# Last branch slabs and half of W_out as unsplit float32 products, roots with a scale, the i·x product on VectorE, and a new order on every engine

## The chip, the cores and the metric

The kernel runs on all 8 cores of one Trainium2 chip, one launch, without collectives. Every core computes 128 of the 1024 output rows. The metric is the device time of the slowest core, in microseconds (us).

## The reference, cut to what matters

```python
h = rms_norm(x, pre_norm_w)                      # x: 1024 x 1024
z = h @ w_in + b_in                              # q k v f_logit gate_a x_r gate_r mg_a mg_r
y_a = forgetting_attention(q, k, v, log_sigmoid(f_logit))       # 16 heads of 64
y_a = (y_a * silu(gate_a)) @ w_branch_a
xc = causal_depthwise_conv(x_r, conv_w, conv_b)                  # 4 taps
r = sigmoid(xb @ rg_wa + rg_ba);  i = sigmoid(xb @ rg_wx + rg_bx)   # 16 blocks of 64
a = exp(-8 * r * softplus(-lam))
u = sqrt(1 - a*a) * (i * xc);  h_t = a_t * h_(t-1) + u_t
y_r = (h_t * silu(gate_r)) @ w_branch_r
m = sigmoid(mg_a) * y_a + sigmoid(mg_r) * y_r
out = x + rms_norm(m @ w_out, post_norm_w)
```

## The kernel before, in words

Core c owns rows 128c to 128c+127. Its x holds these rows last and the rows before them ahead; missing rows are padding, cut off by `valid`. Keys, values and the recurrence are computed for all 1024 positions, queries, gates and output for the own 128.

**Split products.** Nearly every large product is made in three float32r passes. An operand w is copied by ScalarE to a rounded `w_hi`, VectorE subtracts (`w_lo = w - w_hi`), and TensorE adds hi·hi, hi·lo and lo·hi into the same bank. The weights come as slabs of 128 x 1024 (512 KB), 78 of them and three narrower ones for the first values, through a ring: `w_lo_f`/`w_lo` with 6 places, `w_hi` with 5. SyncE's `load` of slab n waits until TensorE has used slab n-6 (`s_used`), ScalarE's `slab_hi` casts it, VectorE's `slab_lo` subtracts.

**Start.** For each of 8 tiles of x: `x_squares` (ScalarE, Square with an accumulated sum), `x_mean` (VectorE, sum/1024 + eps), `x_root` (ScalarE), `x_rstd` and `x_normed` (VectorE), `turn_x` (8 transposes on TensorE), `h_high` (ScalarE) and `h_low` (VectorE) to `h_hi`/`h_lo`. The row of pre_norm_w is spread over the partitions by two unsplit float32 products, `spread_pre_w` (L1935), which `x_normed(0)` waits for. `values_first` computes a quarter of V and the forget logits tile by tile.

**Middle.** For i = 0 to 7 (128 channels, 2 heads): `tile_part("xr", i)` and `tile_part("k", i)` (48 matmuls of 512 columns each), `gates(i, g)`, and a filler `chunk` (q, ga, gr, ma, mr) or `values`. `scores(u)` waits among others for `keys_other_half`, a DMA that copies half of `k_hi` to other partitions (issued by ScalarE). Then `row_max`, `exp_row`, `normalise`, `turn_probs`, `probs_hi`/`probs_lo`, `pv(u, g)`, `pv_half`, `pv_sum`, `heads_out`, `heads_gated`. For the recurrence: `gate_r_sigmoid`, `gate_i_sigmoid`, `decay_tanh`, `decay_root`, `decay_exp` on ScalarE, `ix_product` (i times xc) on GpSimd at L484, then `scan_input`, `scan_product`, `scan`, `states_gated` on VectorE. `xr_evacuate(i+1)` and `conv_first(i+1)` wait for that group.

**End.** `branch("wr", kt)` and `branch("wa", kt)` multiply the gated states and heads by the 16 branch slabs (6 matmuls each); slabs `wr` 7 and `wa` 7 come last, with `last_u_high`/`last_u_low` for the last 128 channels. `merge_r`, `merge_a` form m (VectorE), `turn_m` transposes it, `m_high`/`m_low` split it, `w_out` multiplies by W_out (48 matmuls, L1979), which four 1 MB loads (`load_w_out`) bring into the place of `h_lo` and which `w_out_hi`/`w_out_lo` split. `out_squares`, `out_variance`, `out_root`, `out_rstd`, `out_added` and two stores end it.

**What sets the order.** Nothing is scheduled at run time: the calls on each engine stand in a list written out in the code, each engine runs its list in order, and semaphores hold it where data or a buffer are missing. The loads stand in SyncE's list, small loads in GpSimd's.

## Time and profile before

| | us |
|---|---|
| median of 3 runs | 497.71 |
| lowest, highest | 493.58, 510.48 |
| the profiled execution | 497.96 |
| its span on the slowest core (core 1) | 496.2 |
| spans of the eight cores | 487.7 to 496.2 |

The span is counted from the first to the last instruction of a core; the rest of the time, 1.8 us, lies around it. In the profile PE is TensorE's matmuls and PEld its weight loads, DVE is VectorE, ACT is ScalarE, POOL is GpSimd, SP is SyncE; L1979 is a line of the kernel. Unless another core is named, rows are of core 1.

### The profile page before, as it was taken

What the parts mean: (1) busy time and instruction counts of PE and PEld (TensorE: products, weight loads), DVE (VectorE), ACT (ScalarE), POOL (GpSimd) and SP (SyncE); (2) the same over time, 40 slices, a digit from 0 to 9 for tenths busy, and PEclk for the clock granted to TensorE, in tenths of its full rate; (3) what the DMA queues carried; (4) which work ended last, traced back from release to release, by engine and by line L of the source; (5) the groups of instructions that cost most, each with busy time, mean ns of one, the idle gap of its engine ahead of it and who ended that gap; (6) DMA issues with size and microseconds to landing.
All of it is one profiled execution on the core that took longest, in us unless ns stands there. A gap on an engine that the chain in (4) does not pass through costs nothing.

```text
span 496.2 us, 6448 instructions; the slowest of 8 cores (487.7 to 496.2 us)
## 1 busy us (share of the span) xinstructions
PE 458.2 (92%) x2460; PEld 387.6 (78%) x2460; DVE 349.0 (70%) x448; ACT 320.0 (64%) x391; POOL 46.1 (9%) x57
## 2 busy tenths in 40 slices
PE   3499999899999999999999999999999999988685
PEld 0499887678877899888887998887889988767454
DVE  2688867747976855785794637787893379799693
...
GB/s 214 279 100 87 127 44 217 271 123 44 120 291 20 43 51 22 106 46 132 227 70 47 85 7 89 42 162 261 53 40 26 28 87 44 223 225 292 337 28 42
DMA packets 17469, 58.88 MB, mean 119 GB/s; under 512 B 2749, under 2 KB 2749, under 8 KB 17438
## 3 DMA queue, kind: packets, MB, share of 16 engines
...
HBM read 53.87 MB, written 0.72 MB: 110 GB/s over the span
## 4 chain that ended last, share of the span: by engine, by line
PE 74%; DMA 13%; DVE 4%; ACT 4%; issue 3%; POOL 1%; DVEq 0%; ACTq 0%; POOLq 0%
PE ps_a L1760 16%; PE ps_b L1760 14%; DMA w_lo_f<-in_slabs 7%; PE ps_x L1837 5%; PE ps_x L1839 5%; PE ps_x L1838 5%; PE ps_s L1917 3%; DMA k_hi<-k_hi 3%; PE ps_a L1979 3%; PE ps_x L1882 3%; DMA gw_raw<-in_gate_w 2%; PE ps_a L1898 2%; PE ps_s L1866 2%; PE ps_a L1785 1%; PE ps_a L1783 1%
## 5 line engine op out<-in xcount | busy, mean ns | idle before, releaser
L1081 DVE TENSOR_TENSOR w_lo<-w_lo_f,w_hi 128x1024 fp32r<-128x1024 f32 (+2 forms) x81 | 98.4, 1221 | 12.3 <-ACT w_hi L525 12.1
L525 ACT ACTIVATE w_hi<-w_lo_f 128x1024 fp32r<-128x1024 f32 (+2 forms) x81 | 83.4, 1044 | 23.2 <-DMA w_lo_f<-in_slabs 18.1
L1837 PE MATMUL ps_x<-w_hi,h_hi 128*128 128x256 f32 x192 | 54.6, 284 | 0.0
L1838 PE MATMUL ps_x<-w_lo,h_hi 128*128 128x256 f32 x192 | 54.3, 283 | 0.0
L1839 PE MATMUL ps_x<-w_hi,h_lo 128*128 128x256 f32 x192 | 54.3, 283 | 0.0
L1760 PE MATMUL ps_a<-h_hi,w_hi 128*128 128x512 f32 x128 | 42.3, 413 | 0.0
L1760 PE MATMUL ps_b<-h_hi,w_hi 128*128 128x512 f32 x128 | 40.6, 399 | 0.0
L1760 PE MATMUL ps_a<-h_lo,w_hi 128*128 128x512 f32 x128 | 40.5, 398 | 0.0
L1760 PE MATMUL ps_a<-h_hi,w_lo 128*128 128x512 f32 x128 | 40.4, 398 | 0.0
L1760 PE MATMUL ps_b<-h_lo,w_hi 128*128 128x512 f32 x128 | 39.8, 392 | 0.0
L1760 PE MATMUL ps_b<-h_hi,w_lo 128*128 128x512 f32 x128 | 39.7, 391 | 0.0
L1837 PEld LDWEIGHTS ps_x<-w_hi,h_hi 128*128 128x128 f32 x192 | 36.8, 192 | 0.7 <-DVE p_t L1265 0.4
L1838 PEld LDWEIGHTS ps_x<-w_lo,h_hi 128*128 128x128 f32 x192 | 36.8, 192 | 0.4
L1839 PEld LDWEIGHTS ps_x<-w_hi,h_lo 128*128 128x128 f32 x192 | 36.8, 192 | 0.0
L484 POOL TENSOR_TENSOR i_t<-i_t,xc 128x1024 f32<-128x1024 f32 x8 | 19.5, 2437 | 175.7 <-ACT i_t L703 175.6
L730 ACT ACTIVATE p_t<-ps_x 128x512 fp32r<-128x512 f32 x32 | 18.7, 595 | 26.0 <-PE ps_x L1882 21.0
L1207 DVE SCALAR_TENSOR_TENSOR xc<-xpad,prm,xc 128x1024 f32<-128x1024 f32 x24 | 31.7, 1319 | 3.8 <-ACT xc L685 3.5
L1253 DVE TENSOR_REDUCE mx<-ps_s 128x1 f32<-128x1024 f32 x16 | 19.5, 1221 | 20.9 <-PE ps_s L1868 20.8
L1265 DVE TENSOR_TENSOR p_t<-ps_x,p_t 128x512 fp32r<-128x512 f32 x32 | 21.7, 684 | 10.7 <-ACT p_t L730 10.6
L1760 PEld LDWEIGHTS ps_a<-h_lo,w_hi 128*128 128x128 f32 x128 | 24.8, 193 | 5.4
L1760 PEld LDWEIGHTS ps_a<-h_hi,w_lo 128*128 128x128 f32 x128 | 24.7, 193 | 5.4
L1760 PEld LDWEIGHTS ps_b<-h_hi,w_lo 128*128 128x128 f32 x128 | 24.2, 189 | 5.2
(256 smaller groups left out, 1036.0 us busy)
## 6 DMA issues: line engine op xcount, KB each, us to landing
...
```

Source lines behind the costliest of these rows:

```text
L484: nc.gpsimd.tensor_tensor(i_t[:, :], i_t[:, :], xc[:, :], ALU.mult).then_inc(s_ix, 1)
L525: nc.scalar.activation(w_hi[:, m % RING_HI, 0:width(m)], w_lo_f[:, m % RING_LO, 0:width(m)], ACT.Copy).then_inc(s_whi, 1)
L730: nc.scalar.activation(p_t[:, 4 * g:4 * g + 4, 0, :], four(turned_bank(g)), ACT.Copy).then_inc(s_phi, 1)
L1081: nc.vector.tensor_tensor(w_lo[:, m % RING_LO, 0:width(m)], w_lo_f[:, m % RING_LO, 0:width(m)], w_hi[:, m % RING_HI, 0:width(m)].bitcast(f ...
L1207: nc.vector.scalar_tensor_tensor(xc[:, :], xpad[:, j:j + SEQ], par(f"tap{j}", i), xc[:, :], ALU.mult, ALU.add).then_inc(s_conv, 1)
L1253: nc.vector.tensor_reduce(mx[:, u:u + 1], ps_s[:, :], AX.X, ALU.max).then_inc(s_max, 1)
L1265: nc.vector.tensor_tensor(p_t[:, 4 * g:4 * g + 4, 1, :], four(turned_bank(g)), p_t[:, 4 * g:4 * g + 4, 0, :].bitcast(f32), ALU.subtract).t ...
L1760: last = mm(dst[:, b * BANK:(b + 1) * BANK], w[:, cols], h[:, kt, b * BANK:(b + 1) * BANK], start=(kt == 0 and p == 0), stop=(kt == KT - 1 ...
L1837: mm(dst, h_hi[:, kt, tok], whi[:, cols], start=(kt == 0), stop=False)
L1838: mm(dst, h_hi[:, kt, tok], wlo[:, cols], start=False, stop=False)
L1839: last = mm(dst, h_lo[:, kt, tok], whi[:, cols], start=False, stop=(kt == KT - 1))
L1882: last = nc.tensor.transpose(turned_bank(g)[:, t * P:(t + 1) * P], probs[:, b * P:(b + 1) * P], ident[:, :])
```

## The change

1. `branch_raw`: the slabs `wr` 7 and `wa` 7 are no longer split. Their four 128x512 products take the float32 slab and the float32 gated states as they are; `last_u_high`, `last_u_low` and two `slab_hi`/`slab_lo` pairs go. Each product signals by itself (`s_last`), and `merge_r` works by halves.
2. `w_out_raw`: for kt 0 to 3, m (copied whole by `m_copy`) and W_out are multiplied as float32, 8 products; kt 4 to 7 stay split, 24 matmuls. `w_out_hi` runs for two pairs instead of four, `w_out_lo` for 4 slabs instead of 8. The slabs of W_out change places, so that the split ones lie in pairs 0 and 1.
3. The roots take 1/1024 as scale and epsilon as bias: the 8 `x_mean` go, `out_variance` becomes `out_bias`, done between the two `out_squares`.
4. `ix_product` is in VectorE's list, not in GpSimd's.
5. Every list has another order. SyncE loads x tiles 0 and 1 ahead of pre_w, all x ahead of `xr` 0, and at the end `w_out` pair 3 ahead of `wr` 7 and `wa` 7, x_own and post_w last.

```diff
+W_OUT_SPLIT = KT // 2
...
-                    sy.dma_start(wo_raw[:, two, :], slabs[FIRST["wo", 0] + 2 * g:FIRST["wo", 0] + 2 * g + 2].rearrange("k p c -> p k c")).then_inc(s_wo_in[g], 16)
+                    two, of = slice(2 * g, 2 * g + 2), FIRST["wo", 0] + (2 * g + W_OUT_SPLIT) % KT
+                    sy.dma_start(wo_raw[:, two, :], slabs[of:of + 2].rearrange("k p c -> p k c")).then_inc(s_wo_in[g], 16)
...
-                load_pre_w()
                 load_x(0)
                 load_x(1)
+                load_pre_w()
...
+                def m_copy():
+                    act.wait_ge(s_mt, 1)
                     act.wait_ge(s_pv, 2 * HEADS)
-                    nc.scalar.activation(m_hi[:, 4 * g:4 * g + 4, :], four(turned_bank(g)), ACT.Copy).then_inc(s_mhi, 1)
+                    nc.scalar.activation(m_raw[:, 0:4, :], four(turned_bank(0)), ACT.Copy).then_inc(s_mhi, 1)
...
                 def x_root(k):
-                    act.wait_ge(s_var, k + 1)
-                    nc.scalar.activation(st8[:, 2, k:k + 1], st8[:, 1, k:k + 1], ACT.Sqrt).then_inc(s_std, 1)
+                    act.wait_ge(s_eps, 1)
+                    act.wait_ge(s_ss, k + 1)
+                    nc.scalar.activation(st8[:, 2, k:k + 1], st8[:, 0, k:k + 1], ACT.Sqrt, scale=1.0 / D, bias=eps).then_inc(s_std, 1)
...
+                def ix_product(i):
+                    dve.wait_ge(s_i, i + 1)
+                    nc.vector.tensor_tensor(i_t[:, :], i_t[:, :], xc[:, :], ALU.mult).then_inc(s_ix, 1)
...
+                def branch_raw(name, b):
+
+                    n = FIRST[name, KT - 1]
+                    dst, u = (ps_a, gate_r_f) if name == "wr" else (ps_b, gate_a_f)
+                    if b == 0:
+                        pe.wait_ge(s_ur if name == "wr" else s_ua, CT)
+                        pe.wait_ge(w_in_sem[n % RING_LO], 16 * (n // RING_LO + 1))
+                    cols = slice(b * BANK, (b + 1) * BANK)
+                    mm(dst[:, cols], u[:, CT - 1, :], w_lo_f[:, n % RING_LO, cols], start=False, stop=True).then_inc(s_last, 1)
...
+                def w_out_raw(b, kt):
                     cols = slice(b * BANK, (b + 1) * BANK)
...
+                    mm(ps_a[:, cols], m_raw[:, kt, :], wo_raw[:, W_OUT_SPLIT + kt, cols], start=(kt == 0), stop=False)
```

ScalarE at the very start. Before (L643 is `x_squares`, L695 `gate_w_hi`, L525 `slab_hi`, L647 `x_root`, L571 `copy_pre_w`, L652 `h_high`; `xpad` and `xc` hold x tiles 0 and 1):

```order
L643 ACT_TABLE_LOAD
L643 ACTIVATE k_hi,st<-xpad 128x1024
L643 ACTIVATE k_hi,st<-xc 128x1024
L695 ACTIVATE gw_hi<-gw_raw 128x256
L525 ACTIVATE w_hi<-w_lo_f_50 128x816
L647 ACT_TABLE_LOAD
L647 ACTIVATE st<-st 128x1 x2
L525 ACTIVATE w_hi<-w_lo_f_50 128x816
```

and now (L558 is `first_root`, L632 `x_squares`, L637 `x_root`, L563 `copy_pre_w`, L517 `slab_hi`, L642 `h_high`):

```order
L555 DMA prm<-in_prm 128x112
L558 ACT_TABLE_LOAD
L558 ACTIVATE st<-st 128x1
L632 ACTIVATE k_hi,st<-xpad 128x1024
L637 ACTIVATE st<-st 128x1
L632 ACTIVATE k_hi,st<-xc 128x1024
L637 ACTIVATE st<-st 128x1
L563 ACTIVATE merge<-ps_s 128x1024
L517 ACTIVATE w_hi<-w_lo_f_50 128x816 x2
L642 ACTIVATE h_hi<-ps_a 128x8x128
```

The cast of the first gate weights has left the place between the squares and the roots, and one table load instead of two stands ahead of the roots.

TensorE at the end. Before, around `pv(15, 0)` and `pv(15, 1)` (L1898), with the branch slabs `wa` 3 and `wa` 4 (L1961 is `branch`):

```order
L1898 MATMUL ps_s<-p_t,v_st 128x256 x4
L1961 MATMUL ps_b<-w_hi,v_st 128x512 x2
L1961 MATMUL ps_b<-w_lo,v_st 128x512 x2
L1961 MATMUL ps_b<-w_hi,gate_a 128x512 x2
L1898 MATMUL ps_s<-p_t,v_st 128x256 x4
L1961 MATMUL ps_b<-w_hi,v_st 128x512 x2
L1961 MATMUL ps_b<-w_lo,v_st 128x512 x2
L1961 MATMUL ps_b<-w_hi,gate_a 128x512 x2
L1961 MATMUL ps_b<-w_hi,v_st 128x512 x2
L1961 MATMUL ps_b<-w_lo,v_st 128x512 x2
```

and now, from the same two steps (L1870) on (L1940 is `branch`, L1925 `branch_raw`, L1947 `turn_m`, L1956 `w_out_raw`, L1963 `w_out`):

```order
L1870 MATMUL ps_s<-p_t,v_st 128x256 x8
L1940 MATMUL ps_b<-w_hi,v_st 128x512 x2
L1940 MATMUL ps_b<-w_lo,v_st 128x512 x2
L1940 MATMUL ps_b<-w_hi,gate_a 128x512 x2
L1925 MATMUL ps_a<-w_lo_f_50,gate_r_f_55 128x512
L1925 MATMUL ps_b<-w_lo_f_50,gate_a_f_54 128x512
L1925 MATMUL ps_a<-w_lo_f_50,gate_r_f_55 128x512
L1947 MATMUL ps_x<-ident,merge 128x128 x4
L1925 MATMUL ps_b<-w_lo_f_50,gate_a_f_54 128x512
L1956 MATMUL ps_a<-h_lo_f_49,p_t_f_51 128x512 x6
L1947 MATMUL ps_x<-ident,merge 128x128 x4
L1956 MATMUL ps_a<-h_lo_f_49,p_t_f_51 128x512 x2
```

Before, five slabs followed `pv(15, 1)`: `wa` 4, 5, 6, `wr` 7 and `wa` 7, 30 matmuls. Now `wa` 6 follows, and the four raw products; six of the eight raw products of W_out stand ahead of the second group of transposes.

TensorE around `scores(0)` (L1866 to L1868 before, L1838 now). Before, with the end of the chunk `ga` 0 (L1785), `turn_chunk` (L1792) and the tile `xr` 1 (L1760):

```order
L1785 MATMUL ps_x<-w_hi,h_lo 128x512
L1866 MATMUL ps_s<-k_hi,q_st 128x512
L1867 MATMUL ps_s<-k_lo,q_one 128x512
L1866 MATMUL ps_s<-k_hi,q_st 128x512
L1867 MATMUL ps_s<-k_lo,q_one 128x512
L1868 MATMUL ps_s<-mask_b,ident_b 128x128
L1792 MATMUL ps_x<-ident,stage 128x128 x4
L1760 MATMUL ps_a<-h_hi,w_hi 128x512 x2
L1760 MATMUL ps_a<-h_lo,w_hi 128x512 x2
L1760 MATMUL ps_a<-h_hi,w_lo 128x512 x2
L1760 MATMUL ps_a<-h_hi,w_hi 128x512 x2
```

and now, from `turn_chunk` (L1764) on, with the tile `xr` 1 (L1732):

```order
L1764 MATMUL ps_x<-ident,stage 128x128 x4
L1732 MATMUL ps_a<-h_hi,w_hi 128x512 x2
L1732 MATMUL ps_a<-h_lo,w_hi 128x512 x2
L1732 MATMUL ps_a<-h_hi,w_lo 128x512 x2
L1732 MATMUL ps_a<-h_hi,w_hi 128x512 x2
L1732 MATMUL ps_a<-h_lo,w_hi 128x512 x2
L1732 MATMUL ps_a<-h_hi,w_lo 128x512 x2
L1732 MATMUL ps_a<-h_hi,w_hi 128x512 x2
L1732 MATMUL ps_a<-h_lo,w_hi 128x512 x2
L1732 MATMUL ps_a<-h_hi,w_lo 128x512 x2
L1838 MATMUL ps_s<-k_hi,q_st 128x512
L1839 MATMUL ps_s<-k_lo,q_one 128x512
```

`scores(0)` stood right behind `ga` 0. Now five of the eight kt of `xr` 1 stand between, two of them ahead of `turn_chunk`: 30 matmuls.

## Rows read from the trace of the kernel before

**Rows 1.** The page's head, busy time by engine, TensorE's in 40 slices.
```profile
span 496.2 us, 6448 instructions; the slowest of 8 cores (487.7 to 496.2 us)
PE 458.2 (92%) x2460; PEld 387.6 (78%) x2460; DVE 349.0 (70%) x448; ACT 320.0 (64%) x391; POOL 46.1 (9%) x57
...
PE   3499999899999999999999999999999999988685
```
**Rows 2.** Spans of two cores and the mean clock granted to TensorE.
```profile
core 0: 491.0 us, clock 0.983
core 1: 496.2 us, clock 0.973
```
**Rows 3.** Waits of TensorE: total us, times, longest.
```profile
PE ps_s L1866 <- DMA k_hi<-k_hi: 3.0, 2, 2.8
```
**Rows 4.** Timeline of the start: start, duration, engine, operation, idle before.
```profile
2.31 3.75 PE L1935 MATMUL ps_s<-merge,half 1*128 1x512 f32 x4 [2.31 <-DMA merge<-in_pre_w]
...
4.52 1.06 ACT L643 ACTIVATE k_hi<-xpad 128x1024 fp32r<-128x1024 f32 x1 [2.49 <-DMA xpad<-in_x]
...
6.82 1.06 ACT L643 ACTIVATE k_hi<-xc 128x1024 fp32r<-128x1024 f32 x1 [1.15 <-DMA xc<-in_x]
...
13.42 0.42 ACT L695 ACTIVATE gw_hi<-gw_raw 128x256 fp32r<-128x256 f32 x1 [5.45 <-DMA gw_raw<-in_gate_w]
...
14.63 1.28 ACT L647 ACT_TABLE_LOAD   x1
...
16.36 1.28 DVE L1141 SCALAR_TENSOR_TENSOR xpad<-xpad,st,ps_s 128x1024 f32<-128x1024 f32 x1
...
17.78 1.94 PE L1927 MATMUL ps_a<-ident,xpad 128*128 128x128 f32 x8 [11.72 <-DVE xpad L1141]
...
20.84 0.59 PE L1815 MATMUL ps_x<-w_hi,h_hi 128*128 128x272 f32 x1 [1.11 <-ACT h_hi L652]
```
**Rows 5.** Chain that ended last, in order of time: start, us, what.
```profile
52.93 1.39 PE ps_a L1760 x6
...
92.10 7.98 DMA k_hi<-k_hi
...
103.18 8.38 PE ps_a L1760 x30
...
161.98 0.87 PE ps_x L1882 x8
...
398.66 10.96 PE ps_a L1760 x48
...
476.98 13.42 PE ps_a L1979 x48
```
**Rows 6.** One window: engines' busy time, granted clock, DMA share, GB/s.
```profile
100.00:104.00 4.00, 3.88 (x12) 2.98 (x13) 0.79 (x2) 2.40 (x3) 0.00 (x0) 0.50 0.93 293
```
**Rows 7.** Costliest groups on the page: busy us, mean ns, idle before.
```profile
L1081 DVE TENSOR_TENSOR w_lo<-w_lo_f,w_hi 128x1024 fp32r<-128x1024 f32 (+2 forms) x81 | 98.4, 1221 | 12.3 <-ACT w_hi L525 12.1
...
L484 POOL TENSOR_TENSOR i_t<-i_t,xc 128x1024 f32<-128x1024 f32 x8 | 19.5, 2437 | 175.7 <-ACT i_t L703 175.6
```
**Rows 8.** Timeline near 199 us: GpSimd's product and a subtraction on VectorE.
```profile
198.74 2.40 POOL L484 TENSOR_TENSOR i_t<-i_t,xc 128x1024 f32<-128x1024 f32 x1 [19.54 <-ACT i_t L703]
...
199.78 2.44 DVE L1081 TENSOR_TENSOR w_lo<-w_lo_f,w_hi 128x1024 fp32r<-128x1024 f32 x1
```
**Rows 9.** Timeline of the end on core 1.
```profile
433.51 0.47 PE L1866 MATMUL ps_s<-k_hi,q_st 128*128 128x512 f32 x1 [1.02 <-DVE half L1272]
...
468.07 1.06 ACT L525 ACTIVATE w_hi<-w_lo_f 128x1024 fp32r<-128x1024 f32 x1 [4.41 <-DMA w_lo_f<-in_slabs]
...
472.88 0.69 DVE L1307 TENSOR_TENSOR merge<-ps_b,merge 128x512 f32<-128x512 f32 x1 [0.27 <-PE ps_b L1961]
```
**Rows 10.** Timeline of the end on core 0: `scores(14)` and `pv(15, 1)`.
```profile
432.34 0.47 PE L1866 MATMUL ps_s<-k_hi,q_st 128*128 128x512 f32 x1 [1.02 <-DVE half L1272]
...
458.88 1.22 PE L1898 MATMUL ps_s<-p_t,v_st 128*128 128x256 f32 x4 [1.12 <-DVE p_t L1265]
```

More of the change, by code:

```diff
@@ L854, in _ @@
-                probs_hi(3, 0)
-                pv_half(2)
                 slab_hi("v", 1, 1)
                 slab_hi("xr", 3)
+                probs_hi(2, 1)
+                queries_one(2)
+                exp_row(3)
+                conv_first(2)
+                silu(("ga", 1))
+                probs_hi(3, 0)
+                keys_hi(2, 0)
+                probs_hi(3, 1)
+                conv_hi(2)
+                pv_half(2)
                 slab_hi("k", 3)
-                probs_hi(3, 1)
@@ L999, in _ @@
-                slab_hi("mr", 1, 0)
-                decay_exp(6)
-                decay_root(6)
-                gate_w_hi(7)
+                probs_hi(11, 0)
+                conv_first(6)
+                pv_half(10)
+                slab_hi("xr", 7)
+                keys_hi(6, 0)
+                conv_hi(6)
+                probs_hi(11, 1)
+                keys_hi(6, 1)
+                keys_other_half(6, 0)
+                gate_r_sigmoid(6)
+                slab_hi("k", 7)
+                decay_tanh(6)
@@ L1125, in values_lo @@
                                             v_st[:, :, v_pair(k), 0:HD].bitcast(f32), ALU.subtract).then_inc(s_vlo, 1)
-                def x_mean(k):
-                    dve.wait_ge(s_ss, k + 1)
-                    nc.vector.tensor_scalar(st8[:, 1, k:k + 1], st8[:, 0, k:k + 1], 1.0 / D, EPS, ALU.mult, ALU.add).then_inc(s_var, 1)
                 def x_rstd(k):
@@ new lines, in _ @@
+                queries_lo(1, 1)
+                values_lo(2, 2)
+                slab_lo("k", 5)
+                slab_lo("ma", 1, 0)
+                scan(4)
+                states_gated(4)
+                normalise(8)
+                row_max(9)
+                values_lo(2, 3)
+                xr_evacuate(5)
+                slab_lo("ma", 1, 1)
+                conv_tap(5, 1)
+                slab_lo("ma", 1, 2)
+                probs_lo(8, 0)
+                conv_tap(5, 2)
+                gate_w_lo(5)
@@ L1960, in branch @@
                             cols = slice(b * BANK, (b + 1) * BANK)
-                            last = mm(dst[:, cols], z[:, kt, :], w[:, cols], start=(kt == 0 and p == 0), stop=(kt == KT - 1 and p == 2))
+                            last = mm(dst[:, cols], z[:, kt, :], w[:, cols], start=(kt == 0 and p == 0), stop=False)
                     last.then_inc(s_used, 1)
@@ L1969, in turn_m, with w_out @@
                     last.then_inc(s_mt, 1)
-                def w_out(b, k0, k1):
+                def w_out_raw(b, kt):
                     cols = slice(b * BANK, (b + 1) * BANK)
-                    if k0 == 0:
-                        pe.wait_ge(s_yam, 1)
-                    for kt in range(k0, k1):
-                        pe.wait_ge(s_mlo, kt // 4 + 1)
-                        pe.wait_ge(s_wolo, 2 * W_OUT_HI.index(kt // 2) + kt % 2 + 1)
-                        for p, (z, w) in enumerate(((m_hi, wo_hi), (m_hi, wo_lo), (m_lo, wo_hi))):
-                            last = mm(ps_a[:, cols], z[:, kt, :], w[:, kt, cols], start=(kt == 0 and p == 0), stop=(kt == KT - 1 and p == 2))
-                    if k1 == KT:
+                    if kt == 0:
+                        pe.wait_ge(s_yam, b + 1)
+                        pe.wait_ge(s_mhi, 1)
+                    pe.wait_ge(s_wo_in[2 + kt // 2], 16)
+                    mm(ps_a[:, cols], m_raw[:, kt, :], wo_raw[:, W_OUT_SPLIT + kt, cols], start=(kt == 0), stop=False)
+                def w_out(b, kt):
+                    cols, at = slice(b * BANK, (b + 1) * BANK), kt - W_OUT_SPLIT
+                    pe.wait_ge(s_mlo, 1)
+                    pe.wait_ge(s_wolo, at + 1)
+                    for p, (z, w) in enumerate(((m_hi, wo_hi), (m_hi, wo_lo), (m_lo, wo_hi))):
+                        last = mm(ps_a[:, cols], z[:, kt, :], w[:, at, cols], start=False, stop=(kt == KT - 1 and p == 2))
+                    if kt == KT - 1:
                         last.then_inc(s_o_full, 1)
@@ L2111, in _ @@
                 values(1, 2, 1, 0)
+                scores(4)
                 values(1, 2, 1, 1)
@@ L2136, in _ @@
+                chunk("ma", 0, 0, 3)
                 turn_chunk("q", 1)
-                pv(5, 0)
                 pv(5, 1)
-                chunk("ma", 0, 1, 8)
+                chunk("ma", 0, 3, 5)
                 scores(6)
-                tile_part("xr", 4, 0, 5)
+                chunk("ma", 0, 5, 8)
+                tile_part("xr", 4, 0, 7)
+                scores(7)
                 turn_probs(6, 0)
-                tile_part("xr", 4, 5, 7)
+                tile_part("xr", 4, 7, 8)
+                tile_part("k", 4, 0, 2)
@@ L2165, in _ @@
                 values(2, 2, 0, 0)
-                gates(4, 1)
                 values(2, 2, 0, 1)
-                scores(8)
                 values(2, 2, 1, 0)
@@ L2225, in _ @@
                 values(3, 2, 1, 1)
-                scores(12)
                 values(3, 3, 0, 0)
@@ L2230, in _ @@
                 values(3, 3, 1, 1)
-                scores(13)
                 tile_part("xr", 7, 0, 8)
```

1036 lines of the change are left out of this document (492 added, 544 removed).

## The prediction, made before the changed kernel was run

> **What bounds the kernel now.** I read the page's first views, then the spans of the cores, TensorE's waits, the timelines of the start and of the end, the chain, and last the groups. TensorE is busy for 458.2 of 496.2 us, VectorE for 349.0 [rows 1]. So TensorE is the bound, and only its 38 us of idle time, the time that it runs at a lower clock, and work taken from it can be won. Of the idle time 11.7 us is a single wait at the start, for the scaled x tile 0 [rows 4], and 3.0 us are waits of `scores` for the copied keys [rows 3]. The end from `scores(14)` on takes 496.2 - 433.5 = 62.7 us on core 1 and 491.0 - 432.3 = 58.7 us on core 0 [rows 2, 9, 10], with VectorE as busy as TensorE. Between, its slices stand at 9 tenths or more but for one [rows 1]: no order can win much there. The slowest core decides: core 1 is 5.2 us behind core 0 [rows 2].
>
> **The start.** X tiles 0 and 1 are in and squared from 4.52 and 6.82 us on; then ScalarE waits 5.45 us for the gate weights at 13.42, casts, loads a table (1.28), and the first scaled tile starts at 16.36, its transposes at 17.78, the first value product at 20.84 [rows 4]. The change takes the gate weights out of this chain and loads the root's table ahead of the squares. What is late next is pre_w, now behind two x tiles in the queue. In the trace its two products start at 2.31 and take 3.75. I can't see how long a small load waits behind 1 MB; by tile 1, in at 6.8, it lands no later than about 6.8, and no earlier than about 3. That puts the scaled tile 0 at 6.8 + 3.8 = 10.6, or at 7 at best. I take 10.6, since the loads of a queue came in in order here. Then: scaling 1.3, and on ScalarE at 1.06 per 1024 columns [rows 4] the copy of pre_w 1.0 (it waits for the scaling), two casts of 816 columns 0.85 each, and the copy of h 1.0; 0.1 for the signals. First value product at 15.7 instead of 20.84: **-5.1**. Transposes of tile 1 no longer interrupt it (-0.9, eight transposes [rows 5]), as they run while TensorE would wait. From there to the tile `xr` 0 at 52.93 [rows 5] TensorE is full. Tiles of x load ahead of `xr` 0 now, so they come no later than before. The sum is -6.0; the copy of pre_w is on the path of tile 1 too, so I take **-5.5**; ends -1 (x starves the products) and -9 (pre_w early).
>
> **Scores(0).** The copy of keys takes 7.98 us, TensorE waits for it, runs at a granted clock of 0.50 (1.2 GHz) from 100 to 104 us, and the 30 matmuls behind take 8.38 us [rows 5, 6], where 48 of the same take 10.96 later, so 30 take 6.85. Those 30 now stand ahead of `scores(0)`, 6.9 us of cover for a wait of 2.8 [rows 3]. Core 1: 2.8 + 1.5, and half a us for `scores(0)` itself at the lower clock, **-4.8**. On a core with a short wait it is about -1.5, which I take for core 0. Ends 0 and -5.
>
> **The product i·x.** Eight go to VectorE, which does such an operation (two inputs in SBUF, 128x1024) in 1.22 us, against 2.44 on GpSimd [rows 7]: 8 x 1.22 = 9.8 us more for VectorE, less 8 `x_mean`. It has 3 us in 10 to spare [rows 1], and the result comes earlier by 1.2 us and by GpSimd's queue. There is a gain too: while GpSimd multiplied at 198.74 to 201.14, a subtraction on VectorE took 2.44 us instead of 1.22 [rows 7, 8]. Half of that was waiting, and it goes. On TensorE: 0; ends +8.5 (7 groups at 1.22 each, no cover) and -2.
>
> The Trainium skill says more ("SBUF — State Buffer", Who interferes with whom): GpSimd and a VectorE instruction with two SBUF inputs share a read port, and one blocks the other for the whole instruction. By the rule each of the eight products could cost VectorE up to 2.4 us, and moving them would free time instead of costing 9.8. The trace agrees where the two met [rows 8], and elsewhere VectorE was idle or read PSUM; I leave the term at 0 by either.
>
> **Middle orders.** All lists are new. The work of TensorE is the same, so the best that an order can do is some 3 us of small waits, and a bad one costs more. I can't sum it; ends -3 and +5, and I put +2 into the forecast.
>
> **The end.** Prices. A split product of 512 columns is three matmuls, and 48 take 10.96: 0.228 each, 0.69 for three [rows 5]. An unsplit float32 one: two took 3.75 us at the start [rows 4], 1.87 each. The eight transposes at 17.78 took 1.94, eight later ones 0.87 [rows 4, 5], so the start runs at the lower clock, and at the full one I take half, **0.94**; ends 0.69 and 1.87. Per product TensorE pays 0.25 us more, 12 x 0.25 = +3.0. The gain must come from the chain. On core 0, from `pv(15, 1)` at 458.88 to the end at 491.0, it is 32.1 us [rows 2, 10]. Now, in order:
> - `pv`, four matmuls of 256 columns, 0.6, slab `wa` 6 as 6 x 0.228 = 1.4 (beside it the half, sum and gating of head 15), raw `wr` and `wa`, first halves, 1.9: 3.9
> - product and sum of m, first half, 2 x 0.69 [rows 9]: 1.4
> - four transposes 0.5, copy of 512 columns 0.6 [rows 4, 5], second raw half of `wa` partly beside it 0.3: 1.4
> - 8 raw products of W_out 7.5, transposes 0.5, 24 split ones 5.5: 13.5
> - from the last matmul to the end of the span: before 496.2 - (476.98 + 13.42) = 5.8 [rows 1, 5]; less one small step 0.3: 5.5.
>
> Sum **25.7**, so **-6.4** on core 0. What makes `pv(15, 1)` itself come when it does is VectorE: it gains two subtractions ahead of it (the product, slab `wa` 6: +2.4) and loses the scan behind it (2.3) and a W_out subtraction (1.2). Call it 0; ends -2 and +3.
> On core 1 there is more: slab `wa` 7 was waited for 4.41 us by ScalarE; then 8.9 us pass until the first W_out product at 476.98, and the 48 took 13.42 instead of 10.96 [rows 5, 9]. x_own, and two pairs of W_out, 2.5 MB in all, were ahead of that slab in the queue; now one pair, 1 MB, is. At about 290 GB/s [rows 6] that is 5 us earlier, so the wait goes and core 1's end shrinks from 62.7 to core 0's 58.7 - 6.4 = 52.3: **-10.4**.
> What is late next: W_out pairs 0 and 1. Behind `wa` 7 stand 3 MB, 11 us, and casts and subtractions; the split products of kt 6 start some 17 us behind it. Covered by 2 us or so.
>
> **Sum.** Core 0: 491.0 - 5.5 - 1.5 + 2 - 6.4 = 479.6. Core 1: 496.2 - 5.5 - 4.8 + 2 - 10.4 = 477.5. Both meet near 478.5, and the slowest of eight lay 5 us above core 0 before; with two causes of that spread gone I add 3. 478.5 + 3 + 1.8 around the span = 483.3. The profiled execution, 497.96, is the median of the runs, 497.71, within 0.1%: **483 us**.
>
> **Rivals.**
> - *The raw products run at half clock* (chance 0.10). TensorE idles ahead of them, and on core 1 it idled ahead of W_out and got the low clock there. For it: W_out's 48 matmuls on core 1, 13.42 instead of 10.96 [rows 5]. Against: the waits in the new chain are shorter than before. Ten raw products on the path at 1.87 instead of 0.94: +9.3, 492. The Trainium skill has it as a rule ("TensorE: Matmul & The Clock Gate", the HAM clock gate) that an idle array falls to 1.2 GHz and busy work frees it; the trace's 100 to 104 us agree [rows 6].
> - *VectorE becomes the bound of the groups* (0.12). The product stands where VectorE had other work due; no cover: +8.5, 491. For it: VectorE's 70% [rows 1]. Against: 3 in 10 free.
> - *Slower than before: the product blocks VectorE's list* (0.05). GpSimd could sit and wait for ScalarE's sigmoid, 175.6 us in all [rows 7], at no cost. VectorE's list behind it holds every slab's subtraction, and TensorE starves. Each of 8 groups then costs 1.2 + w; from w = 0.7 us on the gain of 14.7 is gone (8 x 1.9 = 15), and at w = 2.5 the time is 483 + 30 = 513. Against it: the product mostly stands a few steps behind its sigmoid.
> - *The start doesn't move* (0.10): x tiles or slabs, not the gate weights, hold it, as the queues are full by then. Start -1 instead of -5.5: 487.5.
>
> **How the numbers follow.** Forecast 0.63, its own range 477 to 488. A measurement of this kernel tells about 2%, 10 us, from no change: faster means below 487.8. Faster: 0.61 of the forecast, 0.06 of the start's rival, 0.04 of each of the first two, 0.75. Slower: 0.05. The rest, 0.20, is within. The range of 8 in 10, 474 to 492, takes in the first two rivals' centres and the early pre_w.
>
> **What would show each step.** Start: the first value product near 15.7, no wait of 11 us. Scores(0): no wait for the keys and no clock of 0.50 near 100 us. End: 25 to 26 us from `pv(15, 1)` to the end, raw products 0.9 to 1.0 us apart. VectorE near 352 us busy. I am wrong if TensorE's waits between 110 and 430 us grow past 8 us, or if the raw products take 1.9.

## The result, and the profile after

| | before | after |
|---|---|---|
| median, us | 496.94 | 471.37 |
| lowest and highest of 4 runs | 493.58, 510.48 | 470.49, 487.2 |
| span of the slowest core in the profile, us | 496.2 | 469.0 |
| mean span of the eight cores, us | 490.9 | 466.4 |

In some runs of either kernel the cores of one die show a lower granted clock (0.937 on two cores in the run of 487.2 us) and the time is longer, so the ratios leave such runs out, and so do the medians given from here on: 496.2 and 471.3 us.

The ratio is 0.9501, 95% interval 0.9435 to 0.9567: 25 us faster. The prediction was 483, range 474 to 492; the time lies below the range.

The page of the changed kernel (slowest core, now core 4), in the lines of [rows 1]:

```profile
span 469.0 us, 6394 instructions; the slowest of 8 cores (463.3 to 469.0 us)
...
PE 447.3 (95%) x2448; PEld 376.8 (80%) x2448; DVE 345.4 (74%) x440; ACT 303.3 (65%) x377; POOL 26.7 (6%) x49
...
PE   2799999999999999999999999999999999998995
```

Its idle time has gone from 38 us to 22, and TensorE's busy time has fallen by 11 us although the unsplit products cost more: busy time of before held stretches at a lower clock, 0.973 in the mean on its slowest core where it is now 0.999. The spans (compare [rows 2]):

```profile
core 0: 464.9 us, clock 0.999
core 1: 467.1 us, clock 0.998
...
core 4: 469.0 us, clock 0.999
```

Where TensorE waits on core 1 (total us, times, longest). The keys' wait of [rows 3] is gone, on the other cores too; what is left beside the start is small:

```profile
PE ps_s L1907 <- DMA merge<-in_pre_w: 7.0, 1, 7.0
PE ps_s L1870 <- ACT probs L713: 1.7, 1, 1.7
PE ps_a L1899 <- DVE xpad L1122: 1.5, 1, 1.5
```

The start on core 1, against [rows 4]. pre_w arrives at 7.0, its products run until 10.7, x tile 0 is scaled behind them, and the first value product stands at 16.30 instead of 20.84:

```profile
4.44 1.06 ACT L632 ACTIVATE k_hi<-xpad 128x1024 fp32r<-128x1024 f32 x1 [1.74 <-DMA xpad<-in_x]
...
6.97 3.75 PE L1907 MATMUL ps_s<-merge,half 1*128 1x512 f32 x4 [6.97 <-DMA merge<-in_pre_w]
...
10.84 1.28 DVE L1122 SCALAR_TENSOR_TENSOR xpad<-xpad,st,ps_s 128x1024 f32<-128x1024 f32 x1 [4.66 <-PE ps_s L1907]
...
12.26 1.94 PE L1899 MATMUL ps_a<-ident,xpad 128*128 128x128 f32 x8 [1.54 <-DVE xpad L1122]
...
16.30 0.57 PE L1787 MATMUL ps_x<-w_hi,h_hi 128*128 128x272 f32 x1
```

The window that showed a granted clock of 0.50 in [rows 6], now on core 1, at full clock and with no idle time:

```profile
100.00:104.00 4.00, 4.00 (x19) 3.30 (x18) 3.83 (x6) 3.94 (x5) 0.00 (x0) 1.00 0.00 0
```

The product i·x on VectorE, in the groups kept apart by shape (compare [rows 7]): eight of 1.22 us, as estimated. Idle time ahead of them is 2.2 us in all.

```profile
L1213 DVE TENSOR_TENSOR i_t<-i_t,xc 128x1024 f32<-128x1024 f32 x8 | 9.7, 1219 | 2.2 <-ACT i_t L693 2.2
```

The end on core 1, against [rows 9] (L1870 is `pv`, L1925 `branch_raw`, L1956 `w_out_raw`, L1963 `w_out`):

```profile
440.15 1.27 PE L1870 MATMUL ps_s<-p_t,v_st 128*128 128x256 f32 x8
...
443.21 1.13 PE L1925 MATMUL ps_a<-w_lo_f,gate_r_f 128*128 128x512 f32 x2 [0.39 <-DVE gate_r_f L1235]
...
447.11 0.63 PE L1947 MATMUL ps_x<-ident,merge 128*128 128x128 f32 x4 [0.74 <-DVE merge L1292]
...
448.47 5.39 PE L1956 MATMUL ps_a<-h_lo_f,p_t_f 128*128 128x512 f32 x12
453.69 0.60 PE L1947 MATMUL ps_x<-ident,merge 128*128 128x128 f32 x4
454.13 1.88 PE L1956 MATMUL ps_a<-h_lo_f,p_t_f 128*128 128x512 f32 x4
```

One unsplit product is recorded as two instructions. Six of W_out take 453.69 - 448.47 = 5.2 us, 0.87 each. TensorE waits for no slab there any more.

**By stage.** The timeline of each of the eight cores gives the start of the tile `xr` 0 and of `scores(14)`; the means:

| us | start to `xr` 0 | `xr` 0 to `scores(14)` | `scores(14)` to the end |
|---|---|---|---|
| before | 53.3 | 378.7 | 59.0 |
| after | 46.8 | 368.4 | 51.3 |
| difference | -6.5 | -10.3 | -7.7 |
| with slab `wr` 0 (1.4), now ahead of `scores(14)`, put back | -6.5 | **-11.7** | -6.3 |
| predicted, core 0 / core 1 | -5.5 | +0.5 / -2.8 | -6.4 / -10.4 |

The start and the end came out near the prediction. The middle did not. Between 53 and 432 us TensorE was idle for 6.1 to 9.6 us on the cores of before, mean 7.8; between 47 and 415 us of after, 0.1 to 1.6, mean 0.9. Core 1 before and after (the length of the window, then PE's busy time in it):

```profile
53.00:432.00 379.00, 372.56 (x2004) 316.42 (x2003) 264.63 (x306) 252.07 (x297) 39.52 (x40) 0.98 0.34 101
```
```profile
47.00:415.00 368.00, 366.64 (x2010) 313.62 (x2009) 272.27 (x317) 243.92 (x293) 21.00 (x32) 1.00 0.36 108
```

These are waits of core 0 of before that lie there, each small (of the first line its longest, 1.8, is in the end):

```profile
PE ps_x L1882 <- DVE probs L1261: 3.2, 3, 1.8
...
PE ps_a L1792 <- ACT stage L533: 1.6, 1, 1.6
PE ps_s L1866 <- DMA k_hi<-k_hi: 1.6, 1, 1.6
```

### The profile page after: what moved, and what is told of

Same layout as the page of the kernel before. It is cut to its first block, busy times and chain, and to the rows that moved or that the text cites. A ratio compares the mean times of both kernels' runs of the same rounds, so it can differ in the third digit from the quotient of the medians.

```text
span 469.0 us, 6394 instructions; the slowest of 8 cores (463.3 to 469.0 us)
## 1 busy us (share of the span) xinstructions
PE 447.3 (95%) x2448; PEld 376.8 (80%) x2448; DVE 345.4 (74%) x440; ACT 303.3 (65%) x377; POOL 26.7 (6%) x49
## 4 chain that ended last, share of the span: by engine, by line
PE 85%; DMA 8%; DVE 4%; ACT 1%; issue 1%; SPq 1%; DVEq 0%; ACTq 0%
PE ps_a L1732 19%; PE ps_b L1732 19%; PE ps_x L1809 5%; PE ps_x L1810 5%; PE ps_x L1811 5%; DMA w_lo_f<-in_slabs 4%; PE ps_s L1889 4%; DMA xc_hi_f<-in_x 3%; PE ps_a L1870 3%; PE ps_x L1854 3%; PE ps_x L1755 2%; PE ps_a L1757 2%; PE ps_a L1755 2%; PE ps_a L1756 2%; PE ps_x L1757 2%; PE ps_x L1756 2%
## 5 line engine op out<-in xcount | busy, mean ns | idle before, releaser
L1065 DVE TENSOR_TENSOR w_lo<-w_lo_f,w_hi 128x1024 fp32r<-128x1024 f32 (+2 forms) x79 | 94.3, 1206 | 14.4 <-ACT w_hi L517 14.1
L517 ACT ACTIVATE w_hi<-w_lo_f 128x1024 fp32r<-128x1024 f32 (+2 forms) x79 | 81.0, 1042 | 22.9 <-PE ps_b L1732 8.1
L1732 PE MATMUL ps_b<-h_hi,w_hi 128*128 128x512 f32 x128 | 40.8, 400 | 0.0
L1732 PE MATMUL ps_a<-h_hi,w_hi 128*128 128x512 f32 x128 | 40.6, 398 | 0.0
L1732 PE MATMUL ps_b<-h_lo,w_hi 128*128 128x512 f32 x128 | 39.6, 391 | 0.0
L1732 PE MATMUL ps_a<-h_lo,w_hi 128*128 128x512 f32 x128 | 39.6, 390 | 0.0
L1732 PE MATMUL ps_b<-h_hi,w_lo 128*128 128x512 f32 x128 | 39.5, 390 | 0.0
L1732 PE MATMUL ps_a<-h_hi,w_lo 128*128 128x512 f32 x128 | 39.5, 390 | 0.0
L1189 DVE SCALAR_TENSOR_TENSOR xc<-xpad,prm,xc 128x1024 f32<-128x1024 f32 x24 | 30.7, 1281 | 2.3 <-ACT xc L675 1.9
L713 ACT ACTIVATE probs<-ps_s,ngm 128x1024 f32<-128x1024 f32 x16 | 17.9, 1116 | 21.9 <-DVE ngm L1241 19.4
L1109 DVE TENSOR_TENSOR v_st<-ps_x,v_st 128x512 fp32r<-128x512 f32 x14 | 9.6, 688 | 30.2 <-ACT v_st L552 30.1
L675 ACT ACTIVATE xc<-xpad,prm 128x1024 f32<-128x1024 f32 x8 | 10.0, 1246 | 29.2 <-DVE xpad L1185 29.2
L1732 PEld LDWEIGHTS ps_b<-h_hi,w_lo 128*128 128x128 f32 x128 | 24.0, 188 | 5.2
L1732 PEld LDWEIGHTS ps_b<-h_lo,w_hi 128*128 128x128 f32 x128 | 24.0, 188 | 5.2
## 6 DMA issues: line engine op xcount, KB each, us to landing
h_lo_f<-in_slabs SPq DMA_DIRECT2D x4, 1024.0 KB, 12.9
xc<-in_x SPq DMA_DIRECT2D x2, 512.0 KB, 12.4
```

Of the source, the lines that this page charges most:

```text
L517: nc.scalar.activation(w_hi[:, m % RING_HI, 0:width(m)], w_lo_f[:, m % RING_LO, 0:width(m)], ACT.Copy).then_inc(s_whi, 1)
L1065: nc.vector.tensor_tensor(w_lo[:, m % RING_LO, 0:width(m)], w_lo_f[:, m % RING_LO, 0:width(m)], w_hi[:, m % RING_HI, 0:width(m)].bitcast(f ...
L1189: nc.vector.scalar_tensor_tensor(xc[:, :], xpad[:, j:j + SEQ], par(f"tap{j}", i), xc[:, :], ALU.mult, ALU.add).then_inc(s_conv, 1)
L1732: last = mm(dst[:, b * BANK:(b + 1) * BANK], w[:, cols], h[:, kt, b * BANK:(b + 1) * BANK], start=(kt == 0 and p == 0), stop=(kt == KT - 1 ...
```

## The experiments

Theory 1: the gain that the prediction lacks is the order of the middle, in waits of TensorE of 0.3 to 5 us and the low clock that follows the long ones. Theory 2: it is i·x, which left GpSimd. Theory 3: it is the clock of before's traced execution, which was 0.81 for 15 us on the four cores of die 0 (rows at the end). Each experiment puts one part of before back into the changed kernel, or does one part alone. Each ratio is to the kernel before, run beside the experiment; it was run so on three occasions, and its medians were 495.6, 498.3 and 495.3 us. So a difference between two experiments can come out 1 to 2 us apart by medians and by ratios; where it does, both are given.

Theory 3 falls by the traces of the result alone. The cores of die 1, which never showed the clock of 0.81, took 378.5 us from `xr` 0 to `scores(14)` before and 368.0 after; those of die 0, which did, 378.9 and 368.7.

### The middle in the old order, first attempt

```diff
-                tile_part("xr", 2, 0, 4)
+                tile_part("xr", 2, 0, 3)
                 turn_chunk("gr", 1)
+                tile_part("xr", 2, 3, 6)
                 scores(3)
+                tile_part("xr", 2, 6, 8)
```

The calls from `xr` 2 to `xr` 7 on TensorE, and of the same part on ScalarE and VectorE, in the order of before (the diff shows the first places of many).

> The changed kernel, with the calls of TensorE from the tile xr 2 to the tile xr 7, and those of ScalarE and VectorE from the slab of xr 3 to the first slab of mr 1, in the order of the kernel before; i times x stays on VectorE. Between the starts of xr 2 and xr 7 the kernel before took 5 to 6 us more than the changed one for the same work (two scores apart). Theory 1, the order itself gives that back: TensorE's waits in the stretch return and the time rises by 3 to 6 us over the changed kernel's 471.4, to 474.5 to 477.5. Theory 2, the middle gained because i times x left GpSimd: the time stays within 1 us of 471.4. Theory 3, the gain is a clock that fell to 0.81 in the traced execution of the kernel before by chance: no waits return, and the time moves only if that clock shows again.

499.26 us, ratio 1.0094 (1.0053 to 1.0135): 28 us over the changed kernel, far outside every theory. The trace says why, and that it settles nothing (core 1; the first line is two waits, of 6.6 and 5.3 us):

```profile
PE ps_x L1809 <- DVE v_st L1109: 11.9, 2, 6.6
...
PE ps_a L1870 <- issue: 4.7, 1, 4.7
```

The wait of 6.6 us stands behind an i·x in front of which VectorE sat for 9.2 us, waiting for its sigmoid. The other two I put down to places where the two orders are joined; that isn't shown. So the later runs cut where both orders have made the same calls on an engine, and keep i·x on GpSimd.

### i·x back on GpSimd

```diff
-                    dve.wait_ge(s_i, i + 1)
-                    nc.vector.tensor_tensor(i_t[:, :], i_t[:, :], xc[:, :], ALU.mult).then_inc(s_ix, 1)
+                    pool.wait_ge(s_i, i + 1)
+                    nc.gpsimd.tensor_tensor(i_t[:, :], i_t[:, :], xc[:, :], ALU.mult).then_inc(s_ix, 1)
```

> The changed kernel with the eight products i times x back on GpSimd, all other lists as changed. Theory 1 (the order): within 1.5 us of 471.4; the product is 1.2 us later each, VectorE 9.8 us less busy. Theory 2 (GpSimd and VectorE block each other, and the result comes late): 474 to 480, with subtractions of 2.4 us on VectorE beside the products, and TensorE waiting for the gates' banks or the convolution.

471.24 us, ratio 0.9508 (0.9479 to 0.9537): no difference, and 1.3 us of idle time in the middle. Theory 2 falls. This kernel (471.2) is the base of the runs on order.

### i·x alone on VectorE, in the kernel before

The same edit the other way, in the kernel before, with `ix_product(i)` three calls ahead of `scan_input(i)`.

> The kernel before with one part of the change: the eight products i times x on VectorE, each three steps ahead of the scan's first step, everything else as it was. The prediction gave 0 on TensorE: within 2 us of the kernel before. Rival (VectorE has no cover at these places): up to 8 x 1.2 = 10 us slower. Rival (GpSimd's lock on VectorE and the late result were on the path): 2 to 5 us faster.

506.94 us, ratio 1.0218 (1.0156 to 1.0279): 10.8 us slower, the size of the first rival. But it is not 8 times 1.2 us. By stage, `xr` 0 to `scores(14)` takes 6.4 us more in the mean and the end from there 4.1 us more. TensorE's idle time in the middle rises from 7.8 to some 12.9 us, and 6.6 of core 1's is one wait. VectorE, ScalarE and TensorE there:

```profile
195.30 1.23 DVE L1219 TENSOR_TENSOR i_t<-i_t,xc 128x1024 f32<-128x1024 f32 x1 [9.22 <-ACT i_t L691]
...
197.69 0.43 DVE L1264 TENSOR_TENSOR half<-ps_a,half 64x256 f32<-64x256 f32 x1
198.15 0.69 DVE L1112 TENSOR_TENSOR v_st<-ps_x,v_st 128x512 fp32r<-128x512 f32 x1
```
```profile
194.15 1.12 ACT L691 ACTIVATE i_t<-ps_s,prm 128x1024 f32<-128x1024 f32 x1
```
```profile
198.90 0.58 PE L1837 MATMUL ps_x<-w_hi,h_hi 128*128 128x256 f32 x1 [6.58 <-DVE v_st L1112]
```

VectorE sat for 9.22 us in front of a product whose sigmoid ScalarE had not yet begun, and the subtraction of V behind it kept TensorE's bank. This is the mechanism of the slower rival in the prediction, and in the middle one place of eight decides: the wait of 6.6 us stands there on all cores, while 6.8 us that VectorE waits for the seventh are followed by no wait of TensorE of 0.8 us or more up to `scores(14)`. In the end VectorE doesn't idle ahead of the eighth product, but it is as busy there as TensorE, and TensorE's waits for it are longer (on core 0 3.55 and 3.11 us for the probabilities and the half of `pv`, where before has 1.80 and 1.95). That is the rival without cover; which of these waits the product causes was not taken apart. The changed kernel's lists have the product where its sigmoid is done; it pays 2.2 us of idle time for all eight.

### scores(0) alone behind five kt of xr 1, in the kernel before

```diff
-                scores(0)
                 turn_chunk("ga", 0)
                 tile_part("xr", 1, 0, 5)
+                scores(0)
+                tile_part("xr", 1, 5, 8)
                 scores(1)
-                tile_part("xr", 1, 5, 8)
                 turn_probs(0, 0)
```

> The kernel before with scores(0) moved behind five of the eight kt of xr 1 and scores(1) behind the last of them, on TensorE alone. The prediction gave this 1.5 us (core 0) to 4.8 us (core 1). Theory 1: the wait for the keys and the clock of 0.50 behind it go, and the time falls by 2 to 4 us. Theory 2 (the wait only moves): the probabilities of heads 0 and 1 come later by as much, turn_probs or pv waits instead, and the time stays within 1 us.

500.98 and 502.92 us, ratio 1.0119 (1.0024 to 1.0214): slower by 1 to 11 us. No wait for the keys is left on any core, but `turn_probs(0)` waits (TensorE and windows of core 1):

```profile
121.57 1.11 PE L1882 MATMUL ps_x<-ident,probs 128*128 128x128 f32 x4 [6.28 <-DVE probs L1261]
```
```profile
116.00:120.00 4.00, 0.00 (x0) 0.00 (x0) 2.46 (x1) 3.96 (x5) 3.27 (x3) 0.68 0.28 102
120.00:124.00 4.00, 2.43 (x8) 2.14 (x9) 3.83 (x6) 1.50 (x4) 0.00 (x0) 0.50 0.00 0
```

Theory 2 of this run holds, and more: the wait is 6.28 us, on every core, where the one for the keys was 0.7 to 5.5 us by core (2.8 on core 1), and the clock of 0.50 comes with it. Between `scores(0)` and `turn_probs(0, 0)` stand eight kt in before, five in the changed kernel, and three here, with the lists of ScalarE and VectorE as they were.

### The stretch of scores(0) in the old order, in the changed kernel

TensorE from `xr` 0 to `turn_probs(0, 1)`, ScalarE from `slab_hi("q", 0, 0)` to the first `silu`, VectorE from `xr_evacuate(0)` to `probs_lo(0, 0)`; on TensorE:

```diff
-                tile_part("xr", 1, 0, 2)
-                turn_chunk("ga", 0)
-                tile_part("xr", 1, 2, 5)
...
                 scores(0)
+                turn_chunk("ga", 0)
+                tile_part("xr", 1, 0, 5)
+                scores(1)
                 tile_part("xr", 1, 5, 8)
-                tile_part("k", 1, 0, 2)
                 turn_probs(0, 0)
-                scores(1)
```

> The same base (471.2) with the stretch from xr 0 to the end of scores(0), scores(1) and turn_probs(0) in the order of the kernel before on TensorE, ScalarE and VectorE. The prediction gave it 1.5 to 4.8 us by core, all of it the wait for the copied keys; the traces of before and after differ by 4.8 to 7.2 us between xr 0 and xr 2. Theory 1 (the wait for the keys and small waits of TensorE before it return): 475 to 478. Theory 2 (only the keys' wait): 473 to 474.5. If the stretch is bound by loads: 471 to 472.

475.26 us, ratio 0.9566 (0.9501 to 0.9631), against 471.2 us and 0.9508 of the base: the intervals overlap. The trace is clearer: mean `xr` 0 to `scores(14)` 371.4 us instead of 369.2, idle time 3.2 instead of 1.3, and the keys are waited for again:

```profile
PE ps_s L1838 <- DMA k_hi<-k_hi: 2.1, 1, 2.1
```

2.2 us in the mean over cores: within the prediction's 1.5 to 4.8 for this part.

### The groups in the old order, second attempt

From the second half of `k` 1 to `pv(13, 1)` on TensorE, ScalarE and VectorE. The first lines that differ on TensorE:

```diff
                 chunk("ga", 1, 0, 1)
                 pv(0, 0)
-                pv(0, 1)
                 chunk("ga", 1, 1, 2)
                 turn_probs(1, 0)
-                chunk("ga", 1, 2, 4)
-                gates(1, 0)
                 turn_probs(1, 1)
+                chunk("ga", 1, 2, 7)
+                pv(0, 1)
```

> The same base (471.2) with everything from the second half of k 1 to pv(13, 1) in the order of the kernel before on TensorE, ScalarE and VectorE; the cuts lie where both orders have done the same calls on each engine, which was not so in the first run of this kind. The prediction had the new order of this part cost 2 us; the traces of before and after have it save 3.7 to 5.9 us between xr 2 and xr 7. Theory 1 (the order saves it, in waits of TensorE of 0.3 to 1 us each): 475 to 477.5. Theory 2 (the gain there is the clock of 0.81 in one die of the traced execution, 2.3 us, or something that the start brings along): 470.5 to 473. The prediction as made: 469.5.

482.54 us, ratio 0.9737 (0.9655 to 0.9819), 11 us over the base, more than theory 1 gave. Part is again my own doing: GpSimd's list was still the new one, in which the merge bias (1 MB) is loaded later. It falls at 215.85 to 217.4 on core 1, beside five slabs that SyncE asks for from 216.99 on; ScalarE then waits for a slab, and TensorE behind it 4.18 us. Two waits at the joint near 120 us cost 1.4 and 1.2. Core 1 (GpSimd's, ScalarE's and TensorE's timelines, a window):

```profile
215.85 1.54 POOL L459 DMA_DIRECT2D merge<-in_b_merge  x2
```
```profile
226.08 1.06 ACT L529 ACTIVATE w_hi<-w_lo_f 128x1024 fp32r<-128x1024 f32 x1 [4.17 <-DMA w_lo_f<-in_slabs]
```

```profile
230.75 0.80 PE L1755 MATMUL ps_x<-w_hi,h_hi 128*128 128x512 f32 x1 [4.18 <-DVE p_t L1259]
```
```profile
232.00:236.00 4.00, 4.00 (x16) 3.56 (x15) 2.33 (x4) 0.98 (x2) 0.00 (x0) 0.50 0.19 48
```

### The whole middle in the old order

The same with both joints moved to where all four engines agree: `xr` 0 and `pv(13, 1)`, GpSimd's list too. On TensorE it is as in the diffs above around `scores(0)`; on GpSimd:

```diff
-                gate_weights(1)
+                load_merge_bias()
                 forget_log()
...
-                ix_product(0)
-                gate_weights(2)
+                gate_weights(1)
                 key_rows(1)
+                ix_product(0)
                 ix_product(1)
+                gate_weights(2)
```

> The changed kernel with i times x on GpSimd (alone 471.2) and everything between the start and the end, from xr 0 to pv(13, 1), in the order of the kernel before on GpSimd, TensorE, ScalarE and VectorE; start and end as changed. This takes away two joints at which the last run of this kind waited (4.2 us for the merge bias that GpSimd then loaded too late, 2.6 us for the softmax of head 1). Theory 1 (the new order of the middle is worth 8 to 12 us, the wait for the keys included): 479 to 484. Theory 2 (the order is worth only what the wait for the keys was, the rest of that run's loss was joints): 473 to 476. The prediction as made: 471.2 + 3 - 2 = 472.

The expectation says that the merge bias was waited for; by the rows above it was a slab that landed late beside it. That slab was asked for at 216.99 and was in at 226.05; in this run, with the bias loaded early, the slab of the same place is asked for at 215.82 and is in at 219.22, and no wait of 4 us is left there.

480.56 us, ratio 0.9688 (0.96 to 0.9776): 9 us over the base, by the ratios and by the medians. Theory 1 holds. Mean `xr` 0 to `scores(14)` is 378.0 us instead of 369.2, +8.8; idle time is 7.4 us, before's 7.8, instead of 1.3. The slowest core (4, span 482.2):

```profile
PE ps_s L1838 <- DMA k_hi<-k_hi: 4.6, 2, 3.9
PE ps_s L1838 <- ACT i_t L705: 2.5, 1, 2.5
PE ps_a L1764 <- ACT stage L537: 1.8, 2, 1.2
```

Core 1 of the same execution waits 0.8 us for the keys and ends at 471.2. So the old order not only waits, it lets what differs from core to core through to TensorE, such as when the copied keys land (a wait of 0.8 to 5.2 us by core): spans of 471.2 to 482.2, where the base has 463.8 to 469.7.

### The start in the old order

```diff
+                load_pre_w()
                 load_x(0)
                 load_x(1)
-                load_pre_w()
```

and the lists of TensorE, ScalarE (with `gate_w_hi(0)` ahead of the roots) and VectorE up to `xr` 0 as before.

> The changed kernel with i times x on GpSimd (which left its time at 471.2) and the start in the order of the kernel before, on SyncE, TensorE, ScalarE and VectorE, up to the tile xr 0; the roots keep their scale. The prediction gave the start 5.5 us. If so, 471.2 + 5.5 = 476.7, within 475 to 478, and TensorE waits some 11 us for x tile 0 again. Rival, from the run with pre_w first, whose first value product came 2 to 4 us earlier without any gain at xr 0: the loads hold the start up to xr 0, and the old order costs 3 us or less, 471.5 to 474.

478.63 us, ratio 0.9626 (0.9583 to 0.9668): +7.4 by the medians, +5.9 by the ratios. `xr` 0 starts at 53.8 in the mean instead of 46.7, 7.1 later, and the wait is back (core 1):

```profile
PE ps_a L1899 <- DVE xpad L1134: 12.0, 1, 12.0
```

### pre_w first

> The changed kernel with the 4 KB load of pre_w ahead of x tiles 0 and 1 instead of behind them. In the changed kernel pre_w arrived at 7.0 to 8.5 us and the scaled x tile 0 waited for its products until 10.8 (core 1) and 12.4 (core 4). If that is the last wait, the products run from 2.3 to 6.1, x tile 0 is scaled right behind its root, at about 6.3 on core 1, the first value product comes 3 to 4.5 us earlier, and the time is 467 to 468.5. Rival: the first slabs of W_in, behind two tiles of x in the same queue, hold the first value product; then it moves by 1 us or less, and the time stays at 470.5 to 471.5.

`load_pre_w()` stands ahead of `load_x(0)`, nothing else. 470.86 us, ratio 0.9498 (0.9466 to 0.953): no difference. The first value product did come at 12.6 to 15.6 us instead of 15.7 to 17.7, but `xr` 0 starts at 46.1 in the mean instead of 46.8. On core 1 (PE, then ACT):

```profile
15.38 0.39 PE L1787 MATMUL ps_x<-w_hi,h_hi 128*128 128x272 f32 x1 [1.18 <-ACT h_hi L642]
...
21.02 0.59 PE L1787 MATMUL ps_x<-w_hi,h_hi 128*128 128x272 f32 x1 [1.94 <-ACT h_hi L642]
```
```profile
18.91 1.06 ACT L632 ACTIVATE k_hi<-xc_hi_f 128x1024 fp32r<-128x1024 f32 x1 [3.03 <-DMA xc_hi_f<-in_x]
```

x tile 2, behind two tiles and three slabs, is the next bound. The expectation had left that out.

### pre_w first, and x tile 2 ahead of the third slab of V

> The changed kernel with pre_w loaded first and x tile 2 ahead of the third slab of V. With pre_w first alone the first value product came 2 to 4 us earlier, but ScalarE then waited 3.0 us for x tile 2 (in at 18.9 on core 1) and TensorE up to 1.9 us for what follows from it. If x tile 2 is the next bound, the time falls by 1 to 3 us against the changed kernel, to 468.5 to 470.5; if the three slabs are, TensorE waits for the third slab instead and the time stays at 470.5 to 472.

The lists of before's start had this order of `load_x(2)` and `load("v", 0, 2)`; all else is as in the run above. 471.66 us, ratio 0.9512 (0.9455 to 0.9569): no difference; now the third slab is late, 2.92 us of waiting on core 4:

```profile
20.06 0.39 PE L1787 MATMUL ps_x<-w_hi,h_hi 128*128 128x272 f32 x1 [2.92 <-DVE w_lo L1065]
```

In the three orders tried, the start of the changed kernel is bound by what its queue brings by 20 us: one load or another is the late one.

### The end of the kernel before

The changed kernel to `pv(13, 1)`, then the end as before: `branch("wr", 7)`, `branch("wa", 7)` and all of W_out split, with before's loads and orders.

```diff
-                branch_raw("wr", 0)
-                branch_raw("wa", 0)
...
+                branch("wr", 7)
+                branch("wa", 7)
                 turn_m(0)
...
-                w_out_raw(0, 0)
+                w_out(0, 0, 2)
```

> The changed kernel up to the pair of heads 13, then the end of the kernel before: all 16 branch slabs and all of W_out split, with the orders of the kernel before from scores(14) on. If the unsplit products are worth what the prediction gave them, scores(14) comes as in the changed kernel, less the slab wr 0 that stood ahead of it, and the end from there takes 58 to 60 us on the cores without a long wait for the last slab: 478 to 482, or 7 to 11 over 471.4. Rival: the end was short because the work ahead of it was earlier in phase (casts and loads ahead), not because of the unsplit products: 472 to 475.

478.39 us, ratio 0.9651 (0.9612 to 0.969): 7 us more than the changed kernel, as expected. `scores(14)` to the end takes 58.3 us in the mean instead of 51.3; less the slab `wr` 0, 5.6. The waits of the split chain are back on core 1:

```profile
PE ps_x L1960 <- DVE merge L1302: 2.4, 2, 1.7
PE ps_x L1874 <- DVE probs L1253: 2.2, 2, 1.6
PE ps_s L1890 <- DVE half L1264: 1.6, 1, 1.6
```

### All of W_out unsplit

```diff
-                    for p, (z, w) in enumerate(((m_hi, wo_hi), (m_hi, wo_lo), (m_lo, wo_hi))):
-                        last = mm(ps_a[:, cols], z[:, kt, :], w[:, at, cols], start=False, stop=(kt == KT - 1 and p == 2))
+                    last = mm(ps_a[:, cols], m_raw[:, kt, :], wo_raw[:, at, cols], start=False, stop=(kt == KT - 1))
```

with `w_out_hi`, `w_out_lo` and `m_low` gone and `m_high` a plain copy.

> The changed kernel with the other half of W_out unsplit as well: 8 more float32 products instead of 24 split matmuls, no casts and no subtractions of W_out. Unsplit products took 0.87 us in the trace, three split matmuls take 0.68: 8 x 0.19 = 1.5 us more if TensorE bounds the end, so 473. Rival: the casts and subtractions and the split of m hold the end, and it gets faster by 1 us or more, 470 or less.

471.42 us, ratio 0.9476 (0.9436 to 0.9517): no difference in time; neither the 473 expected nor the rival's 470. The eight products take 7.03 us, 0.88 each, where 24 split matmuls of the changed kernel stand from 455.71 to 461.47, 5.8 us; the end is 52.4 us in the mean instead of 51.3:

```profile
454.62 7.03 PE L1955 MATMUL ps_a<-h_lo_f,p_t_f 128*128 128x512 f32 x16
```

The price of the products is 1.2 us, 1.5 was expected; the time doesn't show it.

## Why the prediction was wrong, by its own steps

- **Middle orders: this step failed.** The prediction said that between start and end "no order can win much there" and that the work is the same, "so the best that an order can do is some 3 us of small waits", and put +2. Measured: the old order of the middle costs 9 us in the changed kernel, the wait for the keys among them (2.2 in the mean), so some 7 of gain where the prediction had a loss of 2. The slip was in the reading of [rows 1]: a slice of 12.4 us that shows 9 is busy for 90% or more, and 32 such slices have room for many waits of half a microsecond. The windows view over the middle gives the idle time, 6.1 to 9.6 us by core, and the prediction didn't have that number. The lower end, -3, was too near for the same reason, and the sign of being wrong that it named for the middle (waits growing past 8 us) looked the other way: they shrank to 0.9.
- **The start.** -5.5 predicted, -6.5 in the mean by traces, +6 to +7 when undone. pre_w came at 6.4 to 8.5 us, not by 6.8 on all cores, and the first value product at 15.7 to 17.7, not at 15.7. What was late next, x tiles and slabs, the prediction did not name.
- **Scores(0).** The 1.5 to 4.8 us held as sized in the mean (2.2 when undone), but not as a change on TensorE alone: moved alone it made the kernel slower. In the changed kernel, where the cover of 30 matmuls works, `turn_probs(0, 0)` is moved as well.
- **i·x.** 0 predicted; 0 in the changed kernel, by trading it back. By itself it costs 11 us in the lists of before: that this is near the first rival's 8.5 is luck, as it is no price per product. Both rivals, VectorE without cover and VectorE's list blocked, are real there. What the blocking of VectorE by GpSimd was worth doesn't show in the time: with the products on GpSimd again the median is the same. The prediction's reading that elsewhere VectorE was idle or read PSUM was wrong: core 1 of before shows it once more, in an operation with both inputs in SBUF, 2.25 us long where its others take 1.22:

```profile
352.56 2.41 POOL L484 TENSOR_TENSOR i_t<-i_t,xc 128x1024 f32<-128x1024 f32 x1
...
353.81 2.25 DVE L1227 SCALAR_TENSOR_TENSOR xc_lo_f<-xc_hi_f,xc_lo_f 128x1024 f32<-128x1024 f32 x1
```

- **The end.** Core 0: 25.7 us from `pv(15, 1)` predicted; with `pv(15, 1)` at 438.5, four matmuls behind 437.95, it is 26.4. Core 1: 52.3 predicted from `scores(14)`, 51.4 measured, without the slab `wr` 0, and 52.8 with it. Unsplit products: 0.94 taken, 0.87 to 0.90 measured, and no half clock, so that rival falls. Undone, the end costs 7.
- **The slowest core.** +3 over a common 478.5; measured 2.6 over the mean. Right in size.

Undone one at a time, start, middle and end cost 7.4, 9.3 and 7.1 us by the medians, 23.8 in all, and 22 by the ratios; the change made 25. So 1 to 3 us are left without a cause, which is within the intervals. The traces put them in the middle: it gained 11.7 us in the mean over cores, and undone it gives back 8.8. The clock of 0.81 took some 2 us from each of four cores of before, 1 in the mean, and i·x on GpSimd makes the base's middle 0.8 us longer; the rest stays open. Of the 8.8 us, 6.1 are idle time; the other 2.7 may lie in lower clocks and in slower matmuls right behind a wait, which I did not take apart. Why the old order waits at each of its places was read for two of them only.

VectorE was predicted near 352 us busy and is at 345.4.
